# The gate's vector-matrix product: POOL's multiply-add of 256 KB pieces, or TensorE in four 32-column tiles

## The chip, the cores and the metric

The kernel runs on all 8 cores of one Trainium2 chip, one program per core, without communication between them. The metric is the device time of the slowest core in microseconds; here the median of three runs is 263.66 us (262.41 to 264.09). A measurement of this kernel can tell about 1% from no change.

## What is computed

One encoder layer on 1024 tokens of width 1024, float32. `silu(c) @ w_ada + b_ada` gives a shift, a scale and a gate, each a row of 1024 numbers; the change is about the last, `gate = silu(c) @ w_ada[:, 2048:3072] + b_ada[2048:3072]`, a 1 x 1024 vector times a 1024 x 1024 matrix (4 MB).

```
mod = silu(c) @ w_ada + b_ada
shift, scale, gate = split(mod, 3)
h = rmsnorm(x) * (1 + scale) + shift
qa, ka, va, ga, qb, kb, vb, gb = split(h @ w_in)
ya = windowed attention with a sink (8 heads, 2 kv heads)
yb = differential attention (4 heads of 2), lambda from four vectors, rmsnorm per head
y = concat(ya * silu(ga), yb * silu(gb)) @ w_out
return x + gate * y
```

## The kernel before

Each core makes the output of its own 128 tokens. For this it needs keys and values of group B for all 1024 tokens (8 slots of 128), keys and values of group A for three slots, and the projections Q (group B), QA, GA and GB (gates) for its own slot only. Five instruction streams are written out by hand, each in a fixed order, and meet in semaphores. `K`, `V` and the window's keys and values are products in fp32r with weights and activations split in a high and a low part (`three_products`, L416 to L418). Products with own-slot weights (`w_qb`, `w_qa`, `w_ga`, `w_gb`, 2 MB each) are plain float32; the trace shows each such matmul as two MATMUL records.

The order on TensorE (PE) is the table `PROJ`: after the first seven projections comes V3, then A (keys and values of the window), then `project(9)` to `project(17)`: K4, K5, K6, K7, V4, V5, Q, V6, V7. Into these, `turn` (L521) puts transposes of rotated keys; the dictionary `turns` says after which step. Turn 2 stands at the head of K6 (`project(11)`) and needs bank 0, which turn 0 filled and DVE empties with `low_t(0)` (L1153). Then follow QA, the scores and values of group B head by head (`scores`, `turn_b`, `values_b`) with pieces of GA and GB between them, group A, and the output projection.

The gate is made on POOL (GpSimd). SP (SyncE) loads sixteen pieces of 256 KB, `gate_load(n)`, into two buffers; POOL multiplies each by one column of silu(c) (L1511) and adds it to `gate_row` (L1514). Each partition then holds a part of each sum. The two buffers make the load of piece n wait for the sum of piece n - 2. Six pieces are summed before the rotation of Q, two after it, and eight after the rotation of QA. When all are in, PE adds the partitions with a product by ones (`sum_gate(half)`, L669), ACT copies the result back (`copy_gate`, L914), and DVE uses it at the very end (L1400). `sum_gate(0)` stands on PE between `gate_b(3, 4)` and `values_b(3)`. PE's queue is in program order there, so that wait holds up the values of the last head of group B.

On SP, `w_qb` is loaded when K7 is done, behind two gate pieces issued much earlier; `w_out`'s first half (`w_o_a`) stands behind the last gate piece and `x_res`. On POOL the low parts of `w_out` (`low_w_o`, L1549) stand behind the last gate sum. `h_own` (L1526, the own slot's activations as one float32 tensor) is made on POOL before the rotation of K4; Q needs it.

## Time and profile before

| | |
|---|---|
| Median of three runs | 263.66 us (262.41 to 264.09) |
| The profiled execution | span 252.3 us on the slowest core (core 7); no time beside its span is given for it |
| Median less that span | 11.4 us, taken as what lies around it |
| Spans of the 8 cores | 245.4 to 252.3 us |
| Busy share on core 7 | PE 84%, weight loads 64%, DVE 70%, ACT 38%, POOL 62% |
| HBM read on core 7 | 35.89 MB, 16 gate pieces of 256 KB in it |

How to read it: the span runs from the first to the last instruction of one core. "PE L669" is an instruction of TensorE recorded at line 669. In a timeline row the first number is the start in us from the span's start, the second the length, and a bracket gives the idle time of the engine before it and what ended that. `x4` is a count of merged instructions. A busy PE is not PE at its peak, since matmuls are pipelined. The clock of PE is given as a share of full speed: 1.00 is 2.4 GHz, 0.50 is 1.2 GHz.

### The profile page before, as it was taken

How to read it: one execution, taken by the hardware profiler on the slowest of the kernel's cores; microseconds unless marked ns; L12 is line 12 of the kernel's file. 1: busy time of each engine (PE TensorE's matmuls, PEld its weight loads, DVE VectorE, ACT ScalarE, POOL GpSimd, SP SyncE). 2: the span in 40 equal slices, each digit the busy share in tenths (PEclk: the TensorE clock that was granted, in tenths of full speed). 3: DMA queues.
4: the chain of work that ended last, by engine and by line, in shares of the span. 5: the costliest groups of instructions: out<-in, count | busy, mean ns of one | idle time of the engine just before them, and what ended most of it. 6: DMA issues, size and time to landing. Idle time of an engine off the chain costs nothing.

```text
span 252.3 us, 2761 instructions; the slowest of 8 cores (245.4 to 252.3 us)
## 1 busy us (share of the span) xinstructions
PE 211.7 (84%) x967; PEld 160.2 (64%) x967; DVE 177.3 (70%) x256; ACT 95.6 (38%) x167; POOL 155.4 (62%) x132
## 2 busy tenths in 40 slices
PE   0877877888677799999999999989987829996895
PEld 0656566666545489888888477446775418576694
DVE  1545999999986999999764133169787702899924
ACT  2660331723275254223231012075347503956210
POOL 0866898487699160788778792821298768562700
PEclk9995799997997599999999999999999976996799
DMA  5999977989900002000075386799622291000002
GB/s 121 307 334 323 319 237 204 278 231 292 307 2 3 0 0 84 3 0 0 0 161 216 99 182 260 223 327 305 229 83 86 58 364 78 3 0 0 0 0 83
DMA packets 8222, 36.58 MB, mean 145 GB/s; under 512 B 1169, under 2 KB 1809, under 8 KB 6290
## 3 DMA queue, kind: packets, MB, share of 16 engines
q1 hardware_dynamic: 8210, 36.42, 46.0%
q8 instruction: 7, 0.11, 0.2%
q14 instruction: 5, 0.04, 0.0%
HBM read 35.89 MB, written 0.52 MB: 144 GB/s over the span
## 4 chain that ended last, share of the span: by engine, by line
PE 45%; DVE 20%; DMA 19%; POOL 10%; issue 2%; SPq 1%; ACT 1%; POOLq 0%; DVEq 0%; ACTq 0%
DMA gate_in<-in_w_gate 11%; PE ps L416 7%; PE ps L418 7%; PE ps L417 7%; DMA ada_raw<-in_ada 5%; PE ps L584 4%; DMA ada_third<-in_ada 3%; PE ps L496 3%; POOL gate_row L1514 3%; POOL gate_in L1511 3%; PE ps L449 2%; DVE x_sq L1160 2%; DVE ast L1270 2%; DVE xt L1053 2%; POOL wv L1410 2%
## 5 line engine op out<-in xcount | busy, mean ns | idle before, releaser
L1511 POOL TENSOR_TENSOR gate_in<-gate_in,small 128x512 f32<-128x512 f32 x16 | 17.8, 1111 | 22.2 <-DMA gate_in<-in_w_gate 22.2
L416 PE MATMUL ps<-wk,h_a 128*128 128x512 f32 x32 | 14.6, 456 | 11.9 <-DVE h_a L1064 10.5
L1410 POOL TENSOR_TENSOR wk<-w_raw,wk 128x512 fp32r<-128x512 f32 x8 | 14.6, 1824 | 14.4 <-ACT wk L745 14.3
L1514 POOL TENSOR_TENSOR gate_row<-gate_row,gate_in 128x512 f32<-128x512 f32 x16 | 20.7, 1295 | 1.3
L758 ACT ACTIVATE h_a<-xt,small 128x512 fp32r<-128x512 f32 (+1 forms) x9 | 6.1, 674 | 34.6 <-DVE small L1043 31.8
L1053 DVE SCALAR_TENSOR_TENSOR xt<-xt,small,r_x 128x512 f32<-128x512 f32 (+1 forms) x17 | 18.8, 1115 | 0.4 <-ACT r_x L815 0.3
L416 PEld LDWEIGHTS ps<-wk,h_a 128*128 128x128 f32 x32 | 6.6, 206 | 16.1 <-DVE h_a L1064 13.4
L1410 POOL TENSOR_TENSOR wv<-w_raw,wv 128x512 fp32r<-128x512 f32 x8 | 14.8, 1846 | 0.0
L416 PE MATMUL ps<-wv,h_a 128*128 128x512 f32 x32 | 14.7, 460 | 0.0
L1114 DVE TENSOR_REDUCE stat<-sq 128x8 f32<-128x512 f32 (+1 forms) x7 | 4.6, 662 | 13.9 <-ACT sq L796 7.0
L417 PE MATMUL ps<-wv,h_a 128*128 128x512 f32 x32 | 13.9, 435 | 0.0
L1549 POOL TENSOR_TENSOR w_o_a_lo<-w_o_a,w_o_a_hi 128x1024 fp32r<-128x1024 f32 x4 | 9.6, 2417 | 6.8 <-ACT w_o_a_hi L924 6.8
L418 PE MATMUL ps<-wv,h_a 128*128 128x512 f32 x32 | 13.8, 431 | 0.0
L417 PE MATMUL ps<-wk,h_a 128*128 128x512 f32 x32 | 13.8, 430 | 0.0
L418 PE MATMUL ps<-wk,h_a 128*128 128x512 f32 x32 | 13.6, 425 | 0.0
L416 PE MATMUL ps<-wv,h_b 128*128 128x512 f32 x32 | 13.3, 414 | 0.0
L416 PE MATMUL ps<-wk,h_b 128*128 128x512 f32 x32 | 13.0, 407 | 0.0
L1496 POOL TENSOR_TENSOR rot_late<-kn,tab_kb 128x256 f32<-128x256 f32 x8 | 6.6, 844 | 10.1 <-PE ps L510 7.8
L418 PE MATMUL ps<-wk,h_b 128*128 128x512 f32 x32 | 12.5, 392 | 0.0
L418 PE MATMUL ps<-wv,h_b 128*128 128x512 f32 x32 | 12.5, 391 | 0.0
L417 PE MATMUL ps<-wk,h_b 128*128 128x512 f32 x32 | 12.5, 391 | 0.0
L417 PE MATMUL ps<-wv,h_b 128*128 128x512 f32 x32 | 12.5, 390 | 0.0
(242 smaller groups left out, 676.2 us busy)
## 6 DMA issues: line engine op xcount, KB each, us to landing
ada_raw<-in_ada SPq DMA_DIRECT2D x6, 1024.0 KB, 9.4
xt<-in_x_t SPq DMA_DIRECT2D x8, 512.0 KB, 8.8
w_raw<-in_w_kv SPq DMA_DIRECT2D x8, 512.0 KB, 6.8
gate_in<-in_w_gate SPq DMA_DIRECT2D x16, 256.0 KB, 3.1
ada_third<-in_ada SPq DMA_DIRECT2D x2, 1024.0 KB, 11.9
w_qb<-in_w_own SPq DMA_DIRECT2D x1, 2048.0 KB, 11.4
w_qa<-in_w_own SPq DMA_DIRECT2D x1, 2048.0 KB, 10.8
w_ga<-in_w_own SPq DMA_DIRECT2D x1, 2048.0 KB, 10.1
```

The costliest lines, as they stand in the source:

```text
L416: pe.matmul(o, h_of(slot, 0, k), w[:, k, 0, 0:n], start=(k == 0), stop=False)
L417: pe.matmul(o, h_of(slot, 0, k), w[:, k, 1, 0:n], start=False, stop=False)
L418: return pe.matmul(o, h_of(slot, 1, k), w[:, k, 0, 0:n], start=False, stop=(k == NK - 1))
L496: last = pe.matmul(bank[b], h_own[:, k, :], w_qb[:, k, :], start=(k == 0), stop=(k == NK - 1))
L584: last = pe.matmul(bank[7], h_own[:, k, :], w[:, k, :], start=(k == 0), stop=(k == NK - 1))
L758: act.activation((h_a, h_b)[half][:, slots, 0, k, :], xt[:, half, k, tokens].rearrange("p (s t) -> p s t", t=P), ACT.Identity, bias=shift_ ...
L1053: dve.scalar_tensor_tensor(xt[:, half, k, tokens], xt[:, half, k, tokens], scale_a[:, k:k + 1], r_x[:, half, tokens], ALU.mult, ALU.mult). ...
L1410: pool.tensor_tensor(place[:, k, 1, :], w_raw[:, k % 2, half * CW:(half + 1) * CW], place[:, k, 0, :].bitcast(F32), ALU.subtract).then_inc ...
L1496: pool.tensor_tensor(r[:, :, :, here], v[:, :, :, there], sin[:, :, here].unsqueeze(2).broadcast_to([P, slots, n, HD // 2]), ALU.mult).the ...
L1511: pool.tensor_tensor(gate_in[:, n % 2, :], gate_in[:, n % 2, :], silu_c[:, n // 2:n // 2 + 1].broadcast_to([P, CW]), ALU.mult).then_inc(ga ...
L1514: pool.tensor_tensor(gate_row[:, half], gate_row[:, half], gate_in[:, n % 2, :], ALU.add).then_inc(gate_sum, 1)
L1549: pool.tensor_tensor(low, raw, high.bitcast(F32), ALU.subtract).then_inc(wo_lo, 1)
```

## The change

The matrix is loaded in eight pieces of 512 KB (128 rows of it each, full width) into four buffers, and TensorE does the product. `silu_tile` holds silu(c) in the first column of eight 128 x 32 blocks, zeros elsewhere. A piece pair (k = 2p, 2p + 1) takes four float32 matmuls with 32 stationary columns and 512 moving ones; each writes another quarter of bank 3's partitions (0, 32, 64, 96), so that piece parity and half pick the quarter. The pairs go after K6, K7, V4 and V5 (`gate_products`). DVE adds bank 3 to `gate_part`, in which the bias has been loaded, and two matmuls with `gate_pick` (ones in two quarters' rows) sum and spread the halves to all partitions (`spread_gate`), after Q and after V6. ACT copies them to `gate_row` there. The sixteen multiplies and adds of POOL go, and so do `sum_gate` from PE's later part and `copy_gate` from ACT's. `h_own` is made four slots earlier on POOL. One piece of GB moves in front of `values_b(3)`.

```diff
-        gate_in = at(188, "gate_in", [P, 2, CW])
+        gate_in = [at(kib, f"gate_in{i}", [P, D]) for i, kib in enumerate((8, 12, 16, 28))]
+        gate_part = at(190, "gate_part", [P, CW])
+        gate_pick = at(22, "gate_pick", [P, 2, P])
...
+            def gate_load(k):
+                sp.dma_start(gate_in[k % 4][:, :], w_gate[k]).then_inc(gate_loaded[k % 4], 16)
+            sp.wait_ge(h_own_done, 1)
+            sp.wait_ge(proj_done, DONE["A", 0])
+            for k in range(4):
+                gate_load(k)
+            for k in range(4, NK):
+                if k % 2 == 0:
+                    sp.wait_ge(gate_rows, k // 2 - 1)
+                gate_load(k)
             sp.wait_ge(proj_done, DONE["K", NT - 1])
             sp.dma_start(w_qb[:, :, :], w_own[0]).then_inc(qb_in, 16)
...
+            def gate_products(pair):
+                if pair == 0:
+                    take(3, gate_sum, 1)
+                    pe.wait_ge(tile_set, 2)
+                for k in (2 * pair, 2 * pair + 1):
+                    pe.wait_ge(gate_loaded[k % 4], 16 * (k // 4 + 1))
+                for k in (2 * pair, 2 * pair + 1):
+                    for half in range(2):
+                        rows = slice((2 * (k % 2) + half) * P // 4, (2 * (k % 2) + half + 1) * P // 4)
+                        last = pe.matmul(bank[3][rows, :], silu_tile[:, k, :],
+                                         gate_in[k % 4][:, half * CW:(half + 1) * CW], start=(pair == 0),
+                                         stop=(pair == 3), skip_group_check=True)
+                last.then_inc(gate_rows, 1)
+            def spread_gate(half):
+                take(0, gate_copied, half + 1)
+                pe.wait_ge(gate_sum, 1)
+                pe.wait_ge(pick_set, 5)
+                pe.matmul(bank[0], gate_pick[:, half, :], gate_part[:, :], start=True, stop=True).then_inc(gate_mm, 1)
...
             for n in range(9, len(PROJ)):
                 project(n, turns.get(n, {}))
+                if n in (11, 12, 13):
+                    gate_products(n - 11)
+                if n == 14:
+                    gate_products(3)
+                if n in (15, 16):
+                    spread_gate(n - 15)
...
-            gate_b(3, 4)
-            sum_gate(0)
+            gate_b(3, 5)
             values_b(3)
             for n in range(HA + 2):
                 if n == 2:
-                    gate_b(4, 7)
-                    sum_gate(1)
-                    gate_b(7, 8)
+                    gate_b(5, 8)
...
@@ on DVE, after add_rotated(1)
+            dve.memset(gate_pick[:, :, :], 0.0).then_inc(pick_set, 1)
+            dve.wait_ge(pick_set, 1)
+            for group in range(4):
+                dve.memset(gate_pick[P // 4 * group:P // 4 * (group + 1), group % 2, :], 1.0).then_inc(pick_set, 1)
...
@@ on DVE, after low_v(5)
+            dve.wait_ge(gate_rows, 4)
+            dve.wait_ge(gate_bias, 32)
+            dve.tensor_tensor(gate_part[:, :], bank[3], gate_part[:, :], ALU.add).then_inc(gate_sum, 1)
...
@@ on POOL
-                if s == HT + 1:
+                if s == 2:
                     pool.tensor_tensor(h_own[:, :, :], h_a[:, OWN, 0, :, :].bitcast(F32),
                                        h_a[:, OWN, 1, :, :].bitcast(F32), ALU.add).then_inc(h_own_done, 1)
-            for n in range(6):
-                sum_gate(n)
             rope(ROPE_Q, tab_q[:, 0, 0:1, :], tab_q[:, 0, 1:2, :], 1, 2 * HB)
-            for n in range(6, NK):
-                sum_gate(n)
```

On SP, the loads between the parameters and the output; `w_qb`, `w_qa`, `w_ga`, `w_gb` are the own-slot weights, `w_o_a` and `w_o_b` the halves of `w_out`. Before:

```order
L362 DMA gate_row<-in_b_gate 1x1024
L366 DMA gate_in<-in_w_gate 128x512 x2
L372 DMA w_qb<-in_w_own 128x4096
L366 DMA gate_in<-in_w_gate 128x512 x4
L376 DMA w_qa<-in_w_own 128x4096
L366 DMA gate_in<-in_w_gate 128x512 x2
L380 DMA w_ga<-in_w_own 128x4096
L381 DMA w_gb<-in_w_own 128x4096
L383 DMA w_o_b<-in_w_out 128x4096
L366 DMA gate_in<-in_w_gate 128x512 x8
L387 DMA x_res<-in_x_own 128x1024
L389 DMA w_o_a<-in_w_out 128x4096
```

Now:

```order
L366 DMA gate_part<-in_b_gate 1x512 x2
L370 DMA gate_in<-in_w_gate 128x1024 x8
L381 DMA w_qb<-in_w_own 128x4096
L383 DMA w_qa<-in_w_own 128x4096
L385 DMA w_ga<-in_w_own 128x4096
L386 DMA w_gb<-in_w_own 128x4096
L388 DMA w_o_b<-in_w_out 128x4096
L390 DMA x_res<-in_x_own 128x1024
L392 DMA w_o_a<-in_w_out 128x4096
```

All gate pieces now stand ahead of `w_qb`; none stands between `w_o_b` and `w_o_a`.

On DVE, from the add of the second rotated key (`add_rotated(1)`) to the emptying of turns 0 and 1 (`kt_first`). Before:

```order
L1142 TENSOR_TENSOR kn<-kn,rot_late 128x512
L1203 TENSOR_TENSOR par<-par 128x2x64
L1204 TENSOR_REDUCE small<-par 128x2
L1205 TENSOR_SCALAR par<-par 128x128
L1206 TENSOR_SCALAR small<-par 128x8
L1114 TENSOR_REDUCE stat<-sq 128x8
L1120 TENSOR_SCALAR stat<-stat 128x8
L1142 TENSOR_TENSOR kn<-kn,rot 128x512
L1126 RECIPROCAL stat<-stat 128x8
L1134 TENSOR_TENSOR kn<-ps,stat 128x512
L1153 TENSOR_TENSOR kt_first<-ps,kt_first 128x4x128 x2
```

Now the same piece begins:

```order
L1167 TENSOR_TENSOR kn<-kn,rot_late 128x512
L1226 MEMSET gate_pick 128x256
L1229 MEMSET gate_pick 32x128 x4
L1232 TENSOR_TENSOR par<-par 128x2x64
L1233 TENSOR_REDUCE small<-par 128x2
```

Five memsets stand ahead of everything that leads to `low_t(0)`.

On PE, the end of V5, Q and the start of V6 (`w_qb`). Now:

```order
L421 MATMUL ps<-wv,h_b 128x512
L540 MATMUL ps<-gate_in,silu_tile 32x512 x4
L499 MATMUL ps<-w_qb,h_own 128x512 x8
L550 MATMUL ps<-gate_part,gate_pick 128x512
L419 MATMUL ps<-wv,h_b 128x512
```

Before, the rows of `gate_in,silu_tile` and `gate_part,gate_pick` were not there; the other three stood in this order. Q writes bank 3, the bank of the gate's products, so it now waits until DVE has read them.

## Rows read from the trace of the kernel before

**Rows 1.** Spans and granted clock of two of the 8 cores.
```profile
core 6: 247.5 us, clock 0.924
core 7: 252.3 us, clock 0.926
```

**Rows 2.** The page: chain by line, and POOL's gate groups (busy us, mean ns).
```profile
DMA gate_in<-in_w_gate 11%; PE ps L416 7%; PE ps L418 7%; PE ps L417 7%; DMA ada_raw<-in_ada 5%; PE ps L584 4%; DMA ada_third<-in_ada 3%; PE ps L496 3%; POOL gate_row L1514 3%; POOL gate_in L1511 3%; PE ps L449 2%; DVE x_sq L1160 2%; DVE ast L1270 2%; DVE xt L1053 2%; POOL wv L1410 2%
L1511 POOL TENSOR_TENSOR gate_in<-gate_in,small 128x512 f32<-128x512 f32 x16 | 17.8, 1111 | 22.2 <-DMA gate_in<-in_w_gate 22.2
L1514 POOL TENSOR_TENSOR gate_row<-gate_row,gate_in 128x512 f32<-128x512 f32 x16 | 20.7, 1295 | 1.3
```

**Rows 3.** Timeline of PE on core 7: the end of GB's piece, gate, last value.
```profile
200.19 1.02 PE L584 MATMUL ps<-w_gb,h_own 128*128 128x512 f32 x2
...
206.44 2.04 PE L669 MATMUL ps<-gate_row,ones 128*128 128x512 f32 x2 [5.24 <-POOL gate_row L1514]
...
211.38 0.52 PE L574 MATMUL ps<-v_second,at_b 128*128 128x256 f32 x1
```

**Rows 4.** Windows on core 7: busy time of PE, PEld, DVE, ACT, POOL; clock; DMA.
```profile
120.00:140.00 20.00, 20.00 (x97) 16.19 (x96) 12.03 (x19) 5.49 (x11) 15.31 (x15) 1.00 0.45 124
206.00:212.00 6.00, 5.56 (x20) 4.55 (x21) 0.00 (x0) 0.06 (x1) 6.00 (x4) 0.50 0.53 225
```

**Rows 5.** Timeline of PE on core 6, the same place.
```profile
199.07 1.02 PE L584 MATMUL ps<-w_gb,h_own 128*128 128x512 f32 x2
201.68 1.10 PE L669 MATMUL ps<-gate_row,ones 128*128 128x512 f32 x2 [1.59 <-POOL gate_row L1514]
...
204.29 0.34 PE L574 MATMUL ps<-v_second,at_b 128*128 128x256 f32 x1
```

**Rows 6.** Waits of PE on core 7 (us, times, longest).
```profile
PE ps L555 <- DVE prob L1249: 1.9, 1, 1.9
```

**Rows 7.** Waits of PE on core 6.
```profile
PE ps L555 <- DVE prob L1249: 1.5, 3, 1.0
```

**Rows 8.** Timeline of DVE: core 7 (171.32), then core 6 (185.42).
```profile
171.32 1.28 DVE L1249 SCALAR_TENSOR_TENSOR prob<-prob,bst 128x1024 f32<-128x1024 f32 x1
...
185.42 2.40 DVE L1249 SCALAR_TENSOR_TENSOR prob<-prob,bst 128x1024 f32<-128x1024 f32 x1
```

**Rows 9.** The chain of waits on core 7: Q's matmuls.
```profile
139.09 6.87 PE ps L496 x16
```

**Rows 10.** Timeline of PE on core 7: scores, 64 rows a tile.
```profile
164.14 1.08 PE L543 MATMUL ps<-kt_first,q_t 64*128 64x512 f32 x4
...
165.42 0.94 PE L543 MATMUL ps<-kt_second,q_t 64*128 64x512 f32 x4
```

**Rows 11.** Timeline of core 7 around turn 2.
```profile
107.53 1.37 DVE L1203 TENSOR_TENSOR par<-par 128x128 f32<-128x128 f32 x1
...
112.93 1.28 DVE L1153 TENSOR_TENSOR kt_first<-ps,kt_first 128x512 fp32r<-128x512 f32 x2
...
113.94 0.60 PE L521 MATMUL ps<-cst,kn 128*128 128x128 f32 x4
```

**Rows 12.** Timeline of core 7: POOL's `h_own` and DVE beside it.
```profile
118.40 2.41 POOL L1526 TENSOR_TENSOR h_own<-h_a 128x1024 f32<-128x1024 f32 x1
...
119.01 2.35 DVE L1142 TENSOR_TENSOR kn<-kn,rot_late 128x512 f32<-128x512 f32 x1
```

**Rows 13.** The instructions of line 992: duration ns min/median/max.
```profile
L992 DVE MEMSET ones<- x1: 165/165/165, 0.8 to 0.8; 128x128 f32 x1
```

**Rows 14.** Timeline of DVE on core 7: `low_v(5)`.
```profile
139.76 0.69 DVE L1147 TENSOR_TENSOR v_second<-ps,v_second 128x512 fp32r<-128x512 f32 x1 [2.06 <-ACT v_second L805]
```

**Rows 15.** DMA issues on core 7: KB each, median us to landing.
```profile
w_qb<-in_w_own SPq DMA_DIRECT2D x1, 2048.0 KB, 11.4
...
w_ga<-in_w_own SPq DMA_DIRECT2D x1, 2048.0 KB, 10.1
w_gb<-in_w_own SPq DMA_DIRECT2D x1, 2048.0 KB, 16.2
```

More of the change, by code:

```diff
@@ L117, in hymba_kernel @@
         tab_q = sb("tab_q", [P, 2, 2, HD])
-        small = sb("small", [P, 96])
+        small = sb("small", [P, 72])
         stat = sb("stat", [P, 4, 88])
@@ L204, in hymba_kernel @@
         pos_i = small[:, 64:72].bitcast(I32)
-        std_c, rstd_c = small[:, 72:76], small[:, 76:80]
+        std_c, rstd_c = small[:, 64:68], small[:, 68:72]
         ang, ang_n, ang_r, ang_c = (trig[:, i, :] for i in range(4))
@@ L383, in _ @@
             sp.dma_start(w_o[1][:, :, :], w_out[:, NK // 2:, :]).then_inc(wo_in[1], 16)
-            for n in range(NK, 2 * NK):
-                gate_load(n)
             sp.wait_ge(ga_done, 1)
@@ L525, in _ @@
             keys_values_a()
+            def gate_products(pair):
[5 more added lines that the diff above has]
+                for k in (2 * pair, 2 * pair + 1):
+                    for half in range(2):
+                        rows = slice((2 * (k % 2) + half) * P // 4, (2 * (k % 2) + half + 1) * P // 4)
[8 more added lines that the diff above has]
+                pe.matmul(bank[0], gate_pick[:, half, :], gate_part[:, :], start=True, stop=True).then_inc(gate_mm, 1)
             turns = {10: {0: 0, 4: 1}, 11: {0: 2, 4: 3}, 12: {0: ROPE_KA, 4: 5}, 13: {0: 6, 4: 7}, 14: {4: 8},
@@ L663, in project_out @@
                     last.then_inc(o_mm, 1)
-            def sum_gate(half):
-                take(0, gate_copied, half + 1)
-                pe.wait_ge(gate_sum, 2 * NK)
-                pe.matmul(bank[0], ones[:, :], gate_row[:, half * CW:(half + 1) * CW], start=True, stop=True
-                          ).then_inc(gate_mm, 1)
             queries_a(0, 8)
@@ L839, in _, with copy_gate @@
             root_heads(ROPE_Q)
+            def copy_gate(half):
+                act.wait_ge(gate_mm, half + 1)
+                act.activation(gate_row[:, half * CW:(half + 1) * CW], bank[0], ACT.Copy).then_inc(gate_copied, 1)
+            copy_gate(0)
             high_v(6)
+            copy_gate(1)
             high_t(ROPE_Q)
@@ L910, in copy_y @@
                                ACT.Copy).then_inc(y_copied, 1)
-            def copy_gate(half):
-                act.wait_ge(gate_mm, half + 1)
-                act.activation(gate_row[:, half * CW:(half + 1) * CW], bank[0], ACT.Copy).then_inc(gate_copied, 1)
             def high_w_o(block):
@@ L1521, in _ @@
                 if s == 1:
[L1522 to L1524 removed]
+                    pool.wait_ge(u_done[1], NK)
+                    pool.memset(gate_part[:, :], 0.0).then_inc(gate_zero, 1)
+                if s == 2:
                     pool.tensor_tensor(h_own[:, :, :], h_a[:, OWN, 0, :, :].bitcast(F32),
@@ L1539, in _ @@
             rope(ROPE_QA, tab_q[:, 1, 0:1, :], tab_q[:, 1, 1:2, :], 1, HA)
-            for n in range(NK, 2 * NK):
-                sum_gate(n)
             def low_w_o(block):
```

44 lines of the change are left out of this document (11 added, 33 removed).

## The prediction

> **What bounds the kernel now.** I read the spans of the cores first, then the chain of waits, then PE's timeline at the places the change touches. The slowest core is core 7 with 252.3 us; core 6 has 247.5 [rows 1]. The chain says that the gate's loads hold 11% of core 7's span and its POOL work another 6% [rows 2]. That share is an average over one place, so I look at that place. On core 7 PE ends a piece of GB at 201.2, is idle for 5.24 us until POOL's last gate sum, multiplies the gate at half clock and ends the values of head 3 at 211.9: 10.7 us [rows 3]. The window 206 to 212 has a granted clock of 0.50, the 1.2 GHz level, right after that idle time [rows 4]. On core 6 the same way takes from 200.1 to 204.6, 4.5 us, with an idle time of 1.59 and no such fall [rows 5]. So the wait costs core 7 much and core 6 little, and the kernel's time is the slowest core's. Elsewhere PE is the limit: from 120 to 140 it is busy for 20.00 of 20.00 us [rows 4], and whatever is put on it there is paid in full.
>
> My sum is made against the profiled span, 252.3. The median of the runs, 263.66, lies 11.4 above it; I add the change of the span to the median.
>
> **What the removed wait gives.** Without it, core 6 needs 4.5 - 1.6 = 2.9 us for one float32 product of 512 columns and the values. In the new order a second piece of GB, a product of the same size, takes the place of the gate's product, so 2.9 stays. Gain: 1.6 on core 6, 10.7 - 2.9 = 7.8 on core 7.
>
> **What POOL's silence gives.** The sixteen multiplies (mean 1,111 ns) and adds (1,295 ns) leave [rows 2]. Their own 38.5 us were hidden but for the last. But DVE instructions stretch beside them: L1249 takes 1.28 us when POOL is quiet and 2.40 beside a gate sum [rows 8], and PE then waits for it: 1.9 us on core 7, 1.5 on core 6 in all [rows 6, 7]. I take these waits as gained; the bounds are 0 and twice 1.12 = 2.2.
>
> **What leaves PE's later part.** After the values of head 3 there were four pieces of GB and one gate product, now three pieces. A float32 product of 512 columns is two records of 6.87 / 16 = 0.43 us, 0.86 [rows 9]. That is 2 x 0.86 = 1.7 us less, but DVE's chain ends this stretch as often as PE; I take half, 0.8 (bounds 0 and 1.7). The two copies on ACT had slack on both places, nothing.
>
> Together: core 7 falls by 7.8 + 1.9 + 0.8 = 10.5 to 241.8, core 6 by 1.6 + 1.5 + 0.8 = 3.9 to 243.6. Before the added work the slowest is then core 6, and the gain that counts is 252.3 - 243.6 = **8.7 us**.
>
> **What is added, from K5 on.** All of it lies in the stretch where PE is full, and in the same measure on all cores.
>
> *Turn 2.* It starts at 113.94; DVE has emptied bank 0 with the first of the two `kt_first` operations, at 112.93 + 0.64 = 113.57 [rows 11]. Slack 0.3 with the semaphore. Two things now stand ahead of it on DVE. `h_own` moves from 118.4 to right behind POOL's rotation of job 1, some 105.6 to 108.0, and the add of a rotated key beside it waits for its end: 2.35 us instead of 0.8 or less [rows 12]. It starts 1.2 us after `h_own`'s start, so some 1.1 us is lost. And five memsets: one of 128x128 takes 0.165 [rows 13], the first is twice as wide, so 0.33 + 4 x 0.165 = 1.0. DVE is 2.1 late, PE waits 2.1 - 0.3 = **1.8 us** (bounds 0, if the `par` operation, 1.37 long beside POOL in [rows 11], takes up the delay, and 3). POOL's own delay of 2.4 us is hidden: K4's rotation stood idle for its input.
>
> *The four pairs.* Each is four float32 matmuls, eight records of 0.43. One after another, 3.4 us; if the four column tiles run side by side, 0.86. The trace has no column tiles. The nearest rows are the scores, whose two halves stand on different 64 rows of the array [rows 10]. The program has three `kt_first`, three `kt_second`, and the same again for the other half; the row shows four `kt_first` in succession, so a matmul of the second tile started before three of the first. All twelve took 165.42 + 0.94 - 164.14 = 2.22 us. The last four take 0.94, 0.235 each, so twelve in a row would be 2.8 and six beside six 1.4. So tiles do overlap here, 0.8 above the ideal. For the pairs I take the ideal 0.86 plus half of that 0.8: **1.25 us** each (bounds 0.9 and 3.8, the latter with the same 0.4 on top of 3.4).
>
> The Trainium skill (TensorE: Matmul & The Clock Gate, "Part 3: Packing small matmuls") says that three column tiles ran 2.38 times as fast as one by one, but also that weight loads pass a running matmul only when the row group differs and that matmuls never pass each other. The trace disagrees with the last for row tiles [rows 10]; by the rule as written, two records of one tile would block the next tile, since column tiles share all rows, which is the first rival below.
>
> *Bank 3.* Q writes the bank of the pairs and waits for DVE's read. V5 ends at 139.09, when Q starts [rows 9]; `low_v(5)` ends at 140.45, 1.36 later [rows 14]; the add of the bank, a like operation, 0.69, and semaphores 0.25. Q starts 2.3 us after V5, or 1.0 after the last pair where that is later. With 1.25 a pair both agree: the fourth pair is in these 2.3. Stretch from K6 to Q: 3 x 1.25 + 2.3 = **6.05 us**.
>
> *The spreads.* Two products, 2 x 0.86 = **1.7 us**.
>
> *The loads.* `w_qb` came 138.2 (126.8 + 11.4 [rows 15]), 0.9 before Q. Now it is issued after the second pair, with two gate pieces right ahead. Of two 2 MB loads issued 0.37 apart the second lands 16.2 - 10.1 + 0.4 = 6.5 later [rows 15], so 1 MB is 3.2. From K7's end: 1.25 + 0.2 + 3.2 + 11.4 = 16.05 us. Q needs it at 12.3 (139.1 - 126.8) + 2 x 1.25 + 2.3 = 17.1. Slack 1.0, no cost; if that slack goes, Q waits for `w_qb`. The first six pieces come while nothing else is loaded. `w_o_a` comes earlier and is not needed earlier.
>
> Sum: 1.8 + 6.05 + 1.7 = **9.6 us** added, 8.7 gained: +0.9. **Forecast 264.6 us**, no change that can be measured. Chance 0.40.
>
> **Rival 1, slower: the column tiles take turns.** The mechanism is PE's order. Each matmul of a tile has two records on the same tile; if the next tile starts only with the second one, a pair is five records, 5 x 0.43 + 0.4 = 2.5 us; if tiles don't overlap at all, 3.8. Then the last pair sets Q's start: 1.8 + 4 x 2.5 + 1.0 + 1.7 = 14.5, less 8.7 = +5.8, **269.5**; or 1.8 + 4 x 3.8 + 1.0 + 1.7 = 19.7, +11.0, **274.7**. It decides from about 1.7 us a pair on, where 1% is passed. For it: no row shows column tiles, and the tiles share all rows. Against: the overlap in [rows 10]. Chance 0.33 (0.19 and 0.14).
>
> **Rival 2, faster: DVE isn't late and POOL's silence reaches further.** No wait at turn 2, a pair at 1.0: 3 x 1.0 + 2.3 + 1.7 = 7.0 added. Core 6 gains 1.6, 2.2 for two shorter L1249 and the full 1.7, 5.5 in all: 242.0 + 7.0 = 249.0, -3.3, **260.4**. For it: L1203 already waits beside POOL and may absorb the lateness, and POOL no longer stretches DVE anywhere from 133 to 206. Against: DVE has no idle time before turn 2, and POOL's `low_w_o`, freed from the gate, can stretch DVE in the tail instead. Chance 0.24.
>
> **Rival 3: the loads bind.** If the 1 MB costs more than 4.3 us, Q waits for `w_qb`; 2 us more would be 266.6. Chance 0.03.
>
> **How the numbers follow.** 1% is 2.6 us: faster is under 261.0, slower over 266.3. The forecast's own range is 262.2 to 267.0, from turn 2 (0 to 3) and the tail (0 to 1.7); some 0.04 of its 0.40 lies over 266.3. Rival 2 lies under 261.0 with 0.17 and within with 0.07. Faster 0.17 + 0.01 = 0.18; same 0.35 + 0.07 + 0.01 = 0.43; slower 0.33 + 0.04 + 0.02 = 0.39. Range: from 260.2, which holds most of rival 2, to 271.0, which holds the half of rival 1; left out are the full turns, 0.14, and some 0.05 below.
>
> **What the next profile would show.** The pairs: four rows of 32x512; the time from the first start to the next projection's first matmul is 1.25, 2.5 or 3.8. Turn 2: an idle time of PE before it, ended by DVE's `kt_first`. Q: an idle time ended by DVE's `gate_part`, not by the DMA `w_qb`. `values_b(3)` follows GB without a gap, at full clock on all cores. L1249 (now some lines lower) near 1.3 us for all four heads. Wrong would be the sum if the gap between core 7 and the others closes and all cores still lie below 248, or if GB, scores or QA grow a wait for loads.

## The result, and the profile after

The changed kernel took **268.49 us** in the median (267.63 to 269.62, five executions), against 263.66 (262.41 to 264.4, five) of the kernel before: a ratio of 1.0194, 95% interval 1.0136 to 1.0252. Two later measurements gave 1.012 (0.990 to 1.034) and 1.016 (1.007 to 1.025). The range on record holds the time, but the forecast, no change, does not: the kernel became slower by more than the 1% that I called measurable. That the range holds it is luck: it reached to 271.0 for the sake of rival 1, column tiles that take turns, and they don't.

In about half of the executions of either kernel some pairs of cores run at a granted clock of 0.81 for 100 us and more, and the time is then that of such a core, some 10 us above the others'. So cores are compared only with cores of the same clock; "the full clock" stands for cores at 1.00 but for short stretches at 0.50. The changed kernel's profile, spans and mean granted clock by core:

```profile
core 0: 265.0 us, clock 0.855
core 1: 267.8 us, clock 0.825
...
core 4: 260.3 us, clock 0.835
...
core 6: 252.5 us, clock 0.946
core 7: 251.1 us, clock 0.939
```

And a third profile of the kernel before (run before3), in which four cores have the lower clock:

```profile
core 0: 260.2 us, clock 0.849
...
core 2: 250.2 us, clock 0.939
...
core 5: 260.6 us, clock 0.849
...
core 7: 251.2 us, clock 0.918
```

No core had it in the profile on which I predicted. In windows (PE, PEld, DVE, ACT, POOL busy; granted clock; DMA) it looks like this: core 0 after, core 7 after, core 0 of before3. It lies evenly over the stretch, between the levels of 1.2 and 2.4 GHz:

```profile
120.00:140.00 20.00, 20.00 (x92) 14.70 (x91) 9.25 (x18) 4.47 (x9) 9.03 (x10) 0.81 0.43 156
...
120.00:140.00 20.00, 20.00 (x105) 13.80 (x104) 10.16 (x18) 4.53 (x10) 7.03 (x8) 1.00 0.56 201
...
120.00:140.00 20.00, 20.00 (x85) 16.71 (x85) 11.03 (x18) 4.61 (x10) 12.63 (x14) 0.81 0.30 109
```

Over all executions of the study, cores by their mean clock (one group has 0.78 to 0.87, the other 0.89 to 0.97):

| | cores at the full clock | cores at 0.81 | time, no core at 0.81 | time, some at 0.81 |
|---|---|---|---|---|
| before (63 executions with spans) | 247.9 (241.9 to 256.0) | 259.9 (255.8 to 263.6) | 254.1 (28) | 263.1 (35) |
| after (13) | 251.9 (248.2 to 256.2) | 265.1 (259.7 to 267.8) | 257.3 (5) | 268.5 (8) |
| difference | +4.0 | +5.2 | +3.2 | +5.4 |

The kernel before was measured beside the others in four groups of executions; its mean at the full clock lies between 247.2 and 248.4 in them, so differences under about 1 us between such means are not read.

So the first five executions of the kernel before, all at 262.4 us or more, were of the kind with such cores (every execution without them took 257.1 or less), as were all five of the changed kernel. The times compared like with like, +4.8.

Where the time went, by stretches between matmuls of the traces (means of 8 cores, run before2 and after2; then of four cores at 0.81, those of before3 and cores 0 to 3 of the changed kernel's first profile, where cores 4 and 5 left the lower clock at 191; us):

| stretch on PE | full: before | after | | at 0.81: before | after | |
|---|---|---|---|---|---|---|
| K4 to the end of K7 | 24.8 | 29.6 | +4.8 | 28.4 | 30.1 | +1.7 |
| to the first product of Q | 12.1 | 16.7 | +4.6 | 14.0 | 19.0 | +5.0 |
| Q | 7.0 | 7.1 | +0.1 | 8.6 | 8.7 | +0.1 |
| to the end of QA | 18.3 | 20.0 | +1.7 | 21.5 | 23.6 | +2.1 |
| to the first product of GB | 24.9 | 24.9 | 0 | 27.0 | 27.0 | 0 |
| to the first windowed value | 24.9 | 18.0 | -6.9 | 24.2 | 20.7 | -3.5 |
| windowed values | 21.7 | 22.5 | +0.8 | 21.2 | 22.0 | +0.8 |
| to the end | 11.9 | 11.8 | -0.1 | 13.8 | 12.5 | -1.3 |

The first four stretches, the added part, cost 11.2 us at the full clock and 8.9 at 0.81; the others give back 6.2 and 4.0.

**The pairs.** Timeline of PE on core 7 (full clock), core 0 (0.81) of the changed kernel; eight records are merged in a row:

```profile
122.00 0.39 PE L421 MATMUL ps<-wk,h_b 128*128 128x512 f32 x1
122.31 1.07 PE L540 MATMUL ps<-gate_in,silu_tile 128*32 128x512 f32 x8
123.31 0.55 PE L524 MATMUL ps<-cst,kn_ka 128*128 128x128 f32 x3
...
123.39 1.26 PE L540 MATMUL ps<-gate_in,silu_tile 128*32 128x512 f32 x8
```

A pair takes 1.07 us, 1.26 at 0.81. One record of 512 columns is pipelined every 0.43 [rows 9]; eight in turn would be 3.4. The four tiles run side by side.

**Turns 2 and 0.** PE on core 7 of after2 before turn 2, then the windows behind it:

```profile
113.06 0.39 PE L421 MATMUL ps<-wk,h_b 128*128 128x512 f32 x1
115.47 0.63 PE L524 MATMUL ps<-cst,kn 128*128 128x128 f32 x4 [2.03 <-DVE kt_first L1178]
115.86 0.68 PE L419 MATMUL ps<-wk,h_b 128*128 128x512 f32 x1
...
114.00:116.00 2.00, 0.53 (x5) 0.56 (x6) 1.97 (x5) 0.08 (x1) 1.84 (x3) 0.99 0.88 358
116.00:118.00 2.00, 2.00 (x6) 1.57 (x6) 1.97 (x4) 0.23 (x2) 1.31 (x3) 0.50 0.04 14
118.00:120.00 2.00, 2.00 (x7) 1.57 (x6) 1.60 (x4) 0.47 (x1) 1.92 (x2) 0.66 0.00 0
```

The wait is 2.03, about as long as the 1.8 that I said. What I left out stands below it: after the idle time the granted clock is 0.50, the 1.2 GHz level, for some 3 us, and the twelve matmuls that follow take 4.6 us (115.9 to 120.5) in place of 3.0. The wait cost 3.6 there. Five cores of after2 (0, 3, 4, 6, 7) wait 1.9 to 2.2 before turn 2; on two of them, 4 and 6, the clock doesn't fall, and K4 to K7 takes 28.0 where the other three take 29.7 to 29.8.

The other three cores (1, 2, 5) don't wait at turn 2 at all. They wait 2.8 us one projection earlier, before turn 0, which my sum never mentions, and K4 to K7 takes 30.5. Core 1 of after2, POOL, DVE and PE ("issue" says that the profile names nothing that ended the wait):

```profile
101.63 2.83 POOL L1544 TENSOR_TENSOR h_own<-h_a 128x1024 f32<-128x1024 f32 x1
...
102.71 1.77 DVE L1145 TENSOR_SCALAR stat<-stat 128x6 f32<-128x6 f32 x1
...
105.78 0.62 DVE L1220 TENSOR_TENSOR kn_ka<-ps,stat 128x256 f32<-128x256 f32 x2
...
106.51 0.63 PE L524 MATMUL ps<-cst,kn 128*128 128x128 f32 x4 [2.81 <-issue]
```

Turn 0 needs bank 0, which DVE frees with `kn_ka` (L1220). Ahead of that stands the small operation of L1145, which takes 0.17 on core 7 and here 1.77: it ends at 104.48, and `h_own` on POOL at 104.46. So the place of `h_own` can delay either turn. This is read from the traces; no run moves `h_own` back alone.

A fall of the clock behind a wait stood in the rows of before too [rows 3, 4], at another place; I had read it as a part of the gain and not asked where a new wait would bring it in.

**Q** waits for `gate_part` (core 7, after2), 1.0 behind the last pair, as in the sum:

```profile
145.75 1.06 PE L540 MATMUL ps<-gate_in,silu_tile 128*32 128x512 f32 x8
147.84 1.12 PE L499 MATMUL ps<-w_qb,h_own 128*128 128x512 f32 x2 [1.02 <-DVE gate_part L1255]
```

**POOL's silence.** The DVE operation of [rows 8], now L1281, takes 1.28 for all four heads, and PE's wait for it falls from 1.7 us (mean of eight cores, before2) to 0.4. Columns of the first row: duration min/median/max, first and last start; the second is core 7's list of PE's waits (us, times, longest):

```profile
L1281 DVE SCALAR_TENSOR_TENSOR prob<-prob,bst x4: 1285/1285/1285, 182.1 to 203.7; 128x1024 f32<-128x1024 f32 x4
...
PE ps L586 <- DVE prob L1281: 0.4, 2, 0.2
```

**The wait for the gate.** What the change could win here differs by core and by clock. PE's waits in before3, on core 7 (full clock) and core 0 (0.81), whose list has no L669 at all:

```profile
PE ps L669 <- POOL gate_row L1514: 4.3, 1, 4.3
PE ps L637 <- DVE pt_a L1275: 3.6, 2, 2.0
PE ps L555 <- DVE prob L1249: 1.5, 1, 1.5
...
PE ps L637 <- DVE pt_a L1275: 3.2, 2, 2.6
PE ps L555 <- DVE prob L1249: 0.4, 1, 0.4
```

The profile on which I predicted had 3.2, 4.0 and 3.8 on cores 0, 3 and 5, which my sum, made from cores 6 and 7, never read. Over the twelve cores at the full clock of before2 and before3 the wait before L669 is 0 to 4.3, in the mean 2.4; on the four at 0.81 it is 0, 0, 0 and 0.5. From QA's end to the end of POOL's last sum are 36 to 41 us at either clock, since POOL doesn't slow with TensorE; TensorE itself comes later.

### The profile page after: what moved, and what is told of

Read it like the earlier page. It is cut to its first block, busy times and chain, and to the rows that moved or that the text cites. A ratio compares the mean times of both kernels' runs of the same rounds, so it can differ in the third digit from the quotient of the medians.

```text
span 267.8 us, 2785 instructions; the slowest of 8 cores (251.1 to 267.8 us)
## 1 busy us (share of the span) xinstructions
PE 237.3 (89%) x999; PEld 175.2 (65%) x999; DVE 175.2 (65%) x264; ACT 96.0 (36%) x167; POOL 116.5 (43%) x100
## 4 chain that ended last, share of the span: by engine, by line
PE 63%; DVE 27%; DMA 4%; ACT 3%; issue 2%; SPq 1%; ACTq 0%; DVEq 0%
PE ps L615 9%; PE ps L419 7%; PE ps L421 7%; PE ps L420 7%; PE ps L574 4%; DMA xt<-in_x_t 4%; PE ps L499 3%; DVE xt L1078 3%; PE ps L452 2%; DVE ada_raw L1059 2%; PE ps L605 2%; PE ps L524 2%; DVE h_a L1089 2%; DVE x_sq L1185 2%; PE ps L642 2%; PE ps L540 2%
## 5 line engine op out<-in xcount | busy, mean ns | idle before, releaser
L419 PE MATMUL ps<-wk,h_a 128*128 128x512 f32 x32 | 15.1, 473 | 10.6 <-DVE h_a L1089 9.2
L1562 POOL TENSOR_TENSOR w_o_b_lo<-w_o_b,w_o_b_hi 128x1024 fp32r<-128x1024 f32 x4 | 9.9, 2476 | 29.1 <-ACT w_o_b_hi L948 28.4
L419 PEld LDWEIGHTS ps<-wk,h_a 128*128 128x128 f32 x32 | 7.0, 218 | 14.6 <-DVE h_a L1089 11.8
L419 PE MATMUL ps<-wv,h_b 128*128 128x512 f32 x32 | 15.4, 480 | 0.0
L420 PE MATMUL ps<-wk,h_a 128*128 128x512 f32 x32 | 14.5, 452 | 0.0
L419 PE MATMUL ps<-wk,h_b 128*128 128x512 f32 x32 | 14.4, 451 | 0.0
L421 PE MATMUL ps<-wk,h_a 128*128 128x512 f32 x32 | 14.2, 444 | 0.0
L420 PE MATMUL ps<-wk,h_b 128*128 128x512 f32 x32 | 13.9, 433 | 0.0
L421 PE MATMUL ps<-wv,h_b 128*128 128x512 f32 x32 | 13.8, 432 | 0.0
L421 PE MATMUL ps<-wk,h_b 128*128 128x512 f32 x32 | 13.8, 432 | 0.0
L420 PE MATMUL ps<-wv,h_b 128*128 128x512 f32 x32 | 13.8, 432 | 0.0
L419 PE MATMUL ps<-wv,h_a 128*128 128x512 f32 x32 | 13.7, 429 | 0.0
L420 PE MATMUL ps<-wv,h_a 128*128 128x512 f32 x32 | 13.2, 414 | 0.0
L421 PE MATMUL ps<-wv,h_a 128*128 128x512 f32 x32 | 13.2, 412 | 0.0
L1562 POOL TENSOR_TENSOR w_o_a_lo<-w_o_a,w_o_a_hi 128x1024 fp32r<-128x1024 f32 x4 | 10.2, 2550 | 5.1 <-ACT w_o_a_hi L948 5.1
L1528 POOL TENSOR_TENSOR rot_late<-kn,tab_q 128x256 f32<-128x256 f32 x2 | 1.4, 731 | 24.6 <-DVE kn L1159 24.6
L1532 POOL TENSOR_TENSOR kn<-kn,tab_kb 128x512 f32<-128x512 f32 x8 | 11.2, 1405 | 0.6
## 6 DMA issues: line engine op xcount, KB each, us to landing
ada_third<-in_ada SPq DMA_DIRECT2D x2, 1024.0 KB, 12.1
```

What stands on the lines that cost most here:

```text
L419: pe.matmul(o, h_of(slot, 0, k), w[:, k, 0, 0:n], start=(k == 0), stop=False)
L420: pe.matmul(o, h_of(slot, 0, k), w[:, k, 1, 0:n], start=False, stop=False)
L421: return pe.matmul(o, h_of(slot, 1, k), w[:, k, 0, 0:n], start=False, stop=(k == NK - 1))
L1532: pool.tensor_tensor(v, v, cos.unsqueeze(2).broadcast_to([P, slots, n, HD]), ALU.mult).then_inc(rope_step, 1)
L1562: pool.tensor_tensor(low, raw, high.bitcast(F32), ALU.subtract).then_inc(wo_lo, 1)
```

## The experiments

Two theories of the result stood against each other at first: **A**, both kernels have cores at 0.81, the change wins less there, and its cost was undersized; **B**, the change itself brings the lower clock.

**before2, after2, after3, before3: both kernels again.** No edit.

> The kernel before once more, for its cores. In the changed kernel two to six cores of every execution ran at a granted clock of 0.83 to 0.85 and took 260 to 268 us, the others at 0.93 to 0.95 took 250 to 253.5. Theory A (the lower clock falls on both kernels alike, and the change costs more at it): executions of the kernel before show such cores too, with spans of 258 to 263 us beside the 247 to 252 us of the others, and the time of 263.7 is theirs; their wait of the output's gate row before L669 is short, under 3 us. Theory B (the change brings the lower clock): no core here is under 0.9, all spans are 245 to 253 us, and the time lies some 11 us above the longest span.

> The changed kernel once more, beside the kernel before on the same chip. Both theories: 267.6 to 269.6 us, a ratio of 1.014 to 1.025. Cores at 0.93 to 0.95 take 250 to 254 us, cores at 0.83 to 0.85 take 260 to 268 us. Theory A: as many slow cores as in the kernel before. Theory B: more of them than there.

> The changed kernel a third time, for its executions: executions without slow cores 257.5 us, with slow cores 267 to 269.6 us, and a share of executions with slow cores near the kernel before's on the same chip. If the change itself brought the lower clock, clearly more of its executions than of the kernel before's would have such cores.

> The kernel before once more, with a profile alone. Cores at the full clock 242 to 254 us; its wait before L669 varies from core to core between 0 and 8 us, and is under 1 us on a core at the lower clock if one is among them.

Measured: before2 254.37 us in the median of ten (251.94 to 262.95); three of the ten had two cores each at 0.81, with spans of 256 to 261. after2 257.78 of four (one with four such cores, 267.0), after3 262.5 of four (256.7, 256.9, 268.1, 269.3). Over the study 35 of 63 executions of before had such cores and 8 of 13 of after. B falls: the kernel before has them too. Whether the change makes them somewhat more frequent can't be told from 13 executions. B's number for the time, 11 us above the longest span, falls also: each execution's time is 1.7 to 2.9 us above its longest span.

**one_tile: do the four tiles run side by side?** Changed kernel with all four matmuls of a pair in one tile; the sums of the four are then mixed, and the gate is not computed.

```diff
-                        rows = slice((2 * (k % 2) + half) * P // 4, (2 * (k % 2) + half + 1) * P // 4)
+                        rows = slice(0, P // 4)
...
-                                         gate_in[k % 4][:, half * CW:(half + 1) * CW], start=(pair == 0),
+                                         gate_in[k % 4][:, half * CW:(half + 1) * CW], start=(pair == 0 and k == 0 and half == 0),
```

> The changed kernel with all four matmuls of a pair put into the same 32 partitions, so that they can only run one behind the other (the gate row is then not the reference's: it lacks the split into four groups). Measured in the changed kernel: a pair takes 1.07 us from its first start to its last end in four tiles. Theory side by side: here each pair takes at least four float32 products of 0.87 us, 3.4 us or more, 2.5 us more a pair, 10 us over four pairs on every core, 277 to 280 us. Rival (the tiles of the changed kernel take turns, nothing was won by them): a pair takes as long as there, and the time stays within 1 us.

Measured: 280.29 us in the median of four; cores at the full clock 262.6 in the mean against 251.9, +10.7. A pair in the trace of core 7:

```profile
123.00 3.62 PE L540 MATMUL ps<-gate_in,silu_tile 128*32 128x512 f32 x8
```

3.62 against 1.07: four tiles are 3.4 times as fast as one. The rival, which was my prediction's first rival too, is out. The Trainium skill (TensorE: Matmul & The Clock Gate, "Part 3: Packing small matmuls") gives 2.38 for three column tiles of 32 by 512, and says that matmuls start and end in program order. No run here has three tiles; 3.4 for four agrees in kind. On the order: in the pair at 122.31 above, four records start at 122.314, 122.321, 122.328 and 122.334, and four more from 122.768 on. The records don't name their tile, but two on one tile start 0.43 apart in one_tile, so the first four are read as those of four tiles. The whole matmuls of this pair then start and end in order (the last four records end from 123.360 to 123.380), which agrees; it is the records of different matmuls that interleave.

**thin_pairs: what are the pairs' columns worth?** Changed kernel, all sixteen matmuls with 8 columns:

```diff
-                        last = pe.matmul(bank[3][rows, :], silu_tile[:, k, :],
-                                         gate_in[k % 4][:, half * CW:(half + 1) * CW], start=(pair == 0),
+                        last = pe.matmul(bank[3][rows, 0:8], silu_tile[:, k, :],
+                                         gate_in[k % 4][:, half * CW:half * CW + 8], start=(pair == 0),
```

> The changed kernel with its sixteen gate matmuls cut to 8 of their 512 columns (the gate row is not the reference's); weights, loads, waits and spreads stay. If a pair costs what the trace of the changed kernel shows, 0.87 us a pair at the full clock and 1.05 at the lower, cores at the full clock fall by 3 to 3.5 us, from 251.5 to about 248.3, and the slow ones by 3.7 to 4.2, from 264.8 to about 261. Rival (the pairs mostly fill time in which TensorE would wait for VectorE at the turns of keys): under 1.5 us.

Measured: 257.31 us; cores at the full clock 251.0 in the mean, 0.9 less than with full pairs, which taken alone speaks for the rival. The trace says what happened. A pair is 0.25 long:

```profile
119.62 0.25 PE L540 MATMUL ps<-gate_in,silu_tile 128*32 128x8 f32 x8
```

A pair became 0.82 shorter. K4 to K7, with one pair, fell by 1.0; the way to Q, with three, fell by 1.7, which is two pairs and not three. The fourth stands in front of Q's wait for `gate_part`, and that wait grew by as much, from 1.0 to 1.8 us on all eight cores. Core 1 here:

```profile
141.38 1.12 PE L499 MATMUL ps<-w_qb,h_own 128*128 128x512 f32 x2 [1.83 <-DVE gate_part L1255]
```

So the columns of three pairs are paid and those of the fourth are hidden, as my sum had it. The mean span shows less, for two reasons: Q took 8.8 us on two cores in place of 7.1 (behind the longer wait the granted clock was 0.50 there for some 3 us), and K4 itself began 1.0 later than in after2, before any pair: where K4 begins differs by up to 8 us between cores and executions of one kernel (97 to 105). A difference under 1 us in the mean span of eight cores isn't read from these runs; stretches are.

**free_bank and own_alone: the new waits.** Both are the changed kernel and put Q in bank 2, and the memsets of `gate_pick` behind `add_rotated(8)`. free_bank also moves `h_own` to s = 1:

```diff
-        ("Q", OWN, 3), ("V", 6, 5), ("V", 7, 6))
+        ("Q", OWN, 2), ("V", 6, 5), ("V", 7, 6))
...
-                if s == 2:
+                if s == 1:
+                    pool.wait_ge(proj_done, DONE["V", HT - 1])
```

> The changed kernel with both of its new waits taken away: POOL makes h_own a turn earlier (at s = 1, behind V3's projection), the memsets of gate_pick stand behind add_rotated(8), and Q's projection goes to bank 2, so that it doesn't wait for gate_part's read of bank 3. If the waits are worth what the full clock's cores show, 1.9 us at turn 2 and 1.0 us at Q come off: cores at 0.93 to 0.95 take 247.5 to 250.5 us. If the time is set by the cores at the lower clock, where turn 2 doesn't wait and Q waits 0.8 us, the time falls by 0.8 us at most, to 267 to 269 us. If instead the waits are what set it, it falls by 2.5 to 3 us, to 265.5.

> The changed kernel with the memsets of gate_pick behind add_rotated(8) and Q's projection in bank 2; h_own stays where the change put it, at s = 2. My sum gave turn 2 a wait of 1.1 (h_own) + 1.0 (memsets) - 0.3 (slack) = 1.8 us; the changed kernel showed 1.9 to 2.8 there, and 2.4 when h_own was made a turn earlier (free_bank). If the sum's split holds, 0.8 to 1.8 us is left at turn 2, and from K4 to K7 TensorE takes 28.2 to 28.8 us against 29.6; the wait for bank 3 (1.0) is gone too, 15.7 us from K7 to Q against 16.7. If VectorE is late there for another reason, K4 to K7 stays at 29.6. Cores at the full clock: 249.5 to 250.3 us in the mean, against 251.9. Cores at the lower clock lose 0 to 1 us, to 264 to 265.

Measured: free_bank 254.72 us in the median of ten (254.0 without cores at 0.81, 265.1 with them), full clock 250.3 against 251.9. The bank's wait is gone: K7 to Q 15.7 for 16.7 (Q starts 1.0 earlier, and on one core it now waits 0.3 for `w_qb`). The wait at turn 2 is gone too, on all eight cores, but all eight now wait 1.4 to 2.6 at turn 0, so K4 to K7 still takes 29.0. PE, DVE and POOL on core 7, and DVE in after2:

```profile
109.05 0.63 PE L524 MATMUL ps<-cst,kn 128*128 128x128 f32 x4 [2.54 <-DVE kn_ka L1220]
...
97.89 5.85 DVE L1089 SCALAR_TENSOR_TENSOR h_b<-xt,small,h_b 128x512 fp32r<-128x512 f32 x4
...
97.92 2.97 POOL L1544 TENSOR_TENSOR h_own<-h_a 128x1024 f32<-128x1024 f32 x1
...
97.50 2.72 DVE L1089 SCALAR_TENSOR_TENSOR h_b<-xt,small,h_b 128x512 fp32r<-128x512 f32 x4
```

Beside `h_own` the same four operations take 5.85 us in place of 2.72. Most of that is one of them: it starts at 98.55, with `h_own` under way, takes 2.89 in place of 0.74 and ends 0.55 after `h_own`; two more take 1.2 beside POOL's next operations. Made early, `h_own` delays DVE ahead of turn 0. own_alone, with `h_own` back at s = 2, does better: full clock 249.0 in the mean (five executions, median 266.55, as four of them had cores at 0.81), K4 to K7 26.8 to 27.9 on three of four such cores (30.5 on the fourth), K7 to Q 15.7. Core 1's wait and the windows there:

```profile
PE ps L524 <- DVE kt_first L1178: 1.8, 1, 1.8
...
114.00:116.00 2.00, 1.36 (x8) 1.25 (x9) 2.00 (x4) 0.00 (x0) 1.39 (x2) 1.00 0.03 10
116.00:118.00 2.00, 2.00 (x11) 1.57 (x10) 1.93 (x6) 0.70 (x2) 1.82 (x2) 1.00 0.00 0
```

Here a wait of 1.8 is followed by the full clock. The fourth core, 5, waits 2.8 at turn 0, as cores 1, 2 and 5 of after2 do, and takes the same 30.5: the memsets stand behind turn 0 and do nothing for it. On the three that wait at turn 2 the wait is 0.7 to 1.8 (1.9 to 2.2 in after2) and K4 to K7 takes 27.2. That is 0.8 less than on the two cores of after2 without a fall of the clock, near the 1.0 of the memsets' length, and 2.5 less than on the three with one. In the mean of four cores it is 28.0 for 29.6; of the 3.2 that are left over the kernel before's 24.8, a pair takes 1.0, and the waits behind `h_own`, 1.5 in the mean, most of the rest. Taken together, the bank, the memsets and the falls that go with them are worth 2.9 us of the 4.0 at the full clock; at 0.81 the two stretches fall by 1.3. The full clock's cores came lower than expected, by 0.5.

**no_sums: the most that POOL's silence can win.** Kernel before, POOL's two operations cut to 8 columns, so the gate is not computed; loads, semaphores and TensorE's sums stay:

```diff
-                pool.tensor_tensor(gate_in[:, n % 2, :], gate_in[:, n % 2, :],
-                                   silu_c[:, n // 2:n // 2 + 1].broadcast_to([P, CW]), ALU.mult).then_inc(gate_mult, 1)
+                pool.tensor_tensor(gate_in[:, n % 2, 0:8], gate_in[:, n % 2, 0:8],
+                                   silu_c[:, n // 2:n // 2 + 1].broadcast_to([P, 8]), ALU.mult).then_inc(gate_mult, 1)
```

and the add likewise.

> The kernel before with POOL's multiply and add of each gate piece cut to 8 of its 512 columns; all loads, semaphores and TensorE's sums stay (the gate row is not the reference's). It shows the most that taking this work off POOL can win. By my steps: the wait before L669 goes (2.3 us in the mean of the full clock's cores), and of the waits at L555 (1.7 us in the mean), which I ascribed to POOL, all goes: cores at the full clock 243.5 to 245 us, against 247.6. Rival (POOL's silence has little to do with L555, and a part of the gate wait is given back): 245 to 246.5. Cores at the lower clock: 0 to 2 us under the kernel before's 259.8, if there POOL's sums are ready before TensorE asks; 4 us if the waits are the same at both clocks.

Measured: 247.93 us (four executions, none with cores at 0.81); full clock 242.5 in the mean, **5.4 less** than before, somewhat under the expected 243.5. The stretch from GB to the windowed values takes 19.8 for 24.9, on all cores but for 0.4 the same. No core waits before L669. Of the wait at L555 core 7 keeps

```profile
PE ps L555 <- DVE prob L1249: 0.2, 1, 0.2
```

So both waits were POOL's. The ceiling is 5.4 in the mean of cores (5.8 against the executions of the kernel before beside it). My sum took 8.7 for the slowest core, of which 0.8 was not POOL's; as a time, which the slowest core sets, the ceiling is 6.0 (248.1 for 254.1, both without cores at 0.81), against 7.9. At 0.81 there is no run of it.

**late_sum, early_pieces, mid_pieces: can the wait be had without added products?** All are the kernel before with its order changed alone. late_sum asks for the sums later:

```diff
-            sum_gate(0)
...
-                    sum_gate(1)
+                    sum_gate(0)
...
+                if n == 3:
+                    sum_gate(1)
```

(with ScalarE's copies moved alike, and `y_sq` moved from 188 to 186 KiB).

> The kernel before, with TensorE's two sums of the gate row (sum_gate) and ScalarE's copies of them moved later by two and one windowed head: behind gate_b(4, 7) at n = 2 and at n = 3. No work is added or left out. Theory (what the change wins is TensorE's wait for POOL's last sums, 2.3 us in the mean of eight cores at the full clock, and that wait can be had without the added products): a core without the lower clock falls from 247.6 us in the mean to between 245.3 and 246.6, the rest being given back in the loop of the windowed heads; executions without slow cores fall from 253.9 to between 250.5 and 252.5 us, and those with them stay at 262 to 263 or fall by under 1 us, as their slower TensorE comes late to the sums anyway. Rival (the wait moves with the sums): the same times as the kernel before.

Measured: 252.72 us in the median of eleven, ratio 0.994 (0.988 to 0.9995); full clock 247.3 against 247.9, less than expected (against the executions of the kernel before beside it, 248.4, it is 1.1 less, the low end of what was expected). GB to the windowed values fell from 24.9 to 21.3, and the windowed values rose from 21.7 to 24.6, 1.7 of that being the sums themselves. On four cores the second sum, which now follows the first after one windowed head, waits 0.8 to 2.6 for ScalarE to copy the first out of bank 0. PE's wait on core 5, then the windows of core 1, which has no such wait:

```profile
PE ps L669 <- ACT gate_row L915: 2.6, 1, 2.6
...
210.00:215.00 5.00, 3.45 (x17) 2.21 (x16) 5.00 (x3) 2.87 (x6) 5.00 (x3) 1.00 0.02 10
215.00:220.00 5.00, 3.46 (x13) 2.70 (x13) 4.97 (x7) 1.72 (x4) 5.00 (x3) 0.50 0.00 0
```

DVE and POOL are both full, TensorE waits for DVE (`pt_a`), and then has half its clock. I read this as follows: PE's wait had let DVE run ahead, and without it DVE is the bound on such a core. No run tests that apart from the copies.

early_pieces and mid_pieces ask POOL to be done earlier. POOL sat 9.7 us without a piece while `w_gb` and `w_o_b` loaded. early_pieces puts pieces 8 and 9 ahead of `w_gb`, and 10 and 11 ahead of `w_o_b`; mid_pieces only this:

```diff
             sp.dma_start(w_gb[:, :, :], w_own[3]).then_inc(gb_in, 16)
+            for n in range(NK, NK + 2):
+                gate_load(n)
             sp.wait_ge(qa_done, 1)
             sp.dma_start(w_o[1][:, :, :], w_out[:, NK // 2:, :]).then_inc(wo_in[1], 16)
-            for n in range(NK, 2 * NK):
+            for n in range(NK + 2, 2 * NK):
                 gate_load(n)
```

> The kernel before with only the order of SyncE's loads changed: gate pieces 8 and 9 behind w_ga and ahead of w_gb, pieces 10 and 11 ahead of w_o_b. No work is added or left out, and POOL's sums stay in their order. In the kernel before POOL sits 9.7 us without a piece (core 7, 171.3 to 181.0 us) while w_gb and w_o_b load, which TensorE and ScalarE first want at 189 and 193. Theory (TensorE's wait before L669 comes from POOL's late end at 204.6 us): POOL ends about 8 us earlier, at 196 to 198, the wait (2.3 us in the mean of eight cores at the full clock) goes, and as in late_sum about 1 us of it is given back in the windowed heads: cores at the full clock 245.5 to 246.8 us in the mean against 247.9, executions without slow cores 251.5 to 253 against 254.2, those with slow cores 262 to 263. Rival 1 (w_gb or w_o_b comes late instead): slower than the kernel before. Rival 2 (POOL's work, wherever it lies, slows VectorE by the same sum): within 0.3 us of the kernel before, with more waits at L555.

> The kernel before with SyncE's loads of gate pieces 8 and 9 issued behind w_gb and ahead of w_o_b; nothing else is changed. In early_pieces, where two of them stood ahead of w_gb as well, cores at the full clock took 245.7 us in the mean (before: 247.9), but those at the lower clock 260.5 (before: 259.9), with 0.7 us more between the projection QA and the first product with w_gb. Theory: the 0.7 us came of the pieces that share the loads' bandwidth with w_ga and go here; POOL's sums end 5 us earlier; full clock 245.5 to 246.5, lower clock 259.5 to 260; executions without slow cores 251.5 to 252.8 (before: 254.1), those with them 262.5 to 263 (before: 263.0). Rival: nothing is won, 247.5 to 248 and 254, since VectorE bounds the stage from 175 us on.

Measured: early_pieces 263.29 us (four, all with cores at 0.81); full clock 245.7, but 260.5 at 0.81: no core waits for the gate's sum any more, and on the cores that set these times that wait was not there to be had. mid_pieces **261.32** (252.14 to 262.95, four), against 263.47 (261.06 to 266.06, seven) of the kernel before on the same chip; full clock 244.3 against 247.9, at 0.81 257.8 against 259.9, better than expected at both. With four executions of mixed kind its ratio has no interval, and 261.32 for 263.47 is under the 1% that a time can tell; that its cores are faster at either clock rests on 22 and 10 of them. POOL's first late piece starts 7.0 to 11.9 us after QA's end, where in before2 and before3 it was 13.7 to 17.0, and its last sum ends after 31 to 36 in place of 36 to 41. Core 3 of mid_pieces, then of before3:

```profile
175.36 1.47 POOL L1513 TENSOR_TENSOR gate_in<-gate_in,small 128x512 f32<-128x512 f32 x1 [4.88 <-DMA gate_in<-in_w_gate]
...
177.64 1.04 POOL L1511 TENSOR_TENSOR gate_in<-gate_in,small 128x512 f32<-128x512 f32 x1 [7.78 <-DMA gate_in<-in_w_gate]
```

The wait for the gate's sum is gone on all eight cores; those for `prob` stay, 1.1 to 1.7 us on three of the four cores at the full clock. What wins 2.1 at 0.81, where the gate's wait was 0 to 0.5, stays open. By its cores mid_pieces is the best of the kernels that compute everything, ahead of both the kernel before and the changed one; it does it with one moved loop and no new work.

## Why the prediction was wrong in its sum, point by point

- **What lies around the span (11.4 us): wrong, never questioned, and the step from which the miss follows.** A time lies some 2 us above the longest span. The 11.4 said that the profile was not of the kind of execution that the median was: 252.3 + 2 is 254, the time without cores at 0.81. I took it as overhead and added a full clock's change to a median of the other kind.
- **The gain of 8.7: mis-sized for the cores that set the median.** There, at 0.81, it is 4.0 by the stretches: the wait before L669, from which most of the 8.7 came, is 0 to 0.5 on them, since TensorE comes late to the sums anyway. At the full clock the 8.7 was not far off for the slowest core, though read from two cores of one execution: an added part of 11.2 and times that rise by 3.2 leave 8.0. In the mean of cores it is 6.2 (6.9 up to the windowed values, less 0.8 given back in them, 0.1 gained at the end), and 5.4 of that is POOL's (no_sums).
- **POOL's silence: right.** The operation of L1249 takes 1.28 throughout, the wait falls from 1.7 to 0.4.
- **What leaves the later part (0.8): right.** From the first product of GB to the end are 58.5 us in before2, 53.1 in no_sums and 52.3 in after2; the last 0.8 is what POOL's silence doesn't give.
- **Turn 2 (1.8): the wait right on five of eight cores (1.9 to 2.2), its price and its place not.** The fall of the clock adds up to 1.6 on six of the eight, and on three of them the wait is 2.8 and stands at turn 0, where the small operations ahead of `kn_ka` meet `h_own`. My sum looked at turn 2 alone and gave the clock nothing. With that the added part is 11.2, not 9.6; K4 to K7 costs 3.7 over its pair in the mean, not 1.8.
- **A pair (1.25): a little too dear,** 1.07. The ideal of 0.86 plus a fill of 0.2, not half of the scores' 0.8.
- **Bank 3 (Q 2.3 after V5):** 2.0, with the fourth pair hidden in it, as said (thin_pairs). **Spreads (1.7):** 1.7. **The loads:** no wait for `w_qb`, as said.
- **Rival 1** is refuted by one_tile, **rival 2** by the waits at turns 2 and 0, **rival 3** by the list of waits. The slower result came about by none of them; with 268.49 inside a range that was stretched for rival 1, the number is held by luck and not by the mechanism.

Added 11.2 less 6.2 gives +5.0 from K4 on between after2 and before2; K4 begins 0.6 earlier in after2, so the spans differ by 4.4, and over all executions by 4.0. In the times without cores at 0.81 it is +3.2: the time is that of the slowest core, and the cores at the full clock scatter less around their mean, by 1.9 us in place of 2.9. That the gate's wait was the largest source of the scatter fits its 0 to 4.3 us, but is not shown apart. With cores at 0.81 it is 8.9 - 4.0 = +4.9, measured +5.2 by cores and +5.4 by times.

What stays open: what sets a pair of cores to 0.81 in one execution and not the next, and why the clock falls behind a wait of 1.9 on one core and not on another.

## What to carry to other kernels

Before a profiled span is used as the base of a sum, its clocks and its distance from the times are set against other executions: where the distance is 11 us instead of 2, the profile shows another case than the median. A wait that depends on a race between an engine and loads differs from core to core and with the clock (0 to 5.2 us here, and 0 to 0.5 at 0.81); it is priced over all cores and at the clock of the cores that set the time. A new wait on the full engine is priced with the clock behind it, and an operation that is moved is followed to every wait that it can meet, not to one. And before work is moved onto the engine that is full, one looks where the idle engine sits without data: here two loads, moved, made the cores faster (244.3 for 247.9), and the whole product on TensorE made them slower (251.9).
